# A merge-gate group between each pooled-branch gate group and its pool product

**Profile.** The page is one execution under the profiler, slowest core; times in us unless marked ns, Lnnn a source line. Parts: engine busy times, 40 slices in busy tenths (PEclk is TensorE's granted clock), DMA queues, the critical chain, the costliest instruction groups (busy, mean ns, idle before and its releaser), DMA issues.

```text
span 4050.8 us, 109613 instructions; the slowest of 8 cores (3998.5 to 4050.8 us)
## 1 busy us (share of the span) xinstructions
PE 3517.4 (87%) x45300; PEld 1802.0 (44%) x45300; DVE 2563.1 (63%) x6384; ACT 1709.2 (42%) x3430; POOL 198.4 (5%) x347
## 2 busy tenths in 40 slices
PE   2488888899899999999698996888889999999788
PEld 2244444445455455554343443444444554444333
DVE  4457677766666666664364774677777777776344
ACT  3434444444455455452000443455555565564001
POOL 1000000000000000001000001000000000000010
PEclk9699999999999999999899998999999999999899
DMA  9812111142433343336756444222123232223773
GB/s 227 158 29 45 37 39 38 28 74 63 85 69 78 76 87 71 76 71 123 178 119 135 146 146 78 42 46 50 29 57 61 42 63 50 60 54 60 159 157 146
DMA packets 177298, 339.57 MB, mean 84 GB/s; under 512 B 17920, under 2 KB 126752, under 8 KB 168352
## 3 DMA queue, kind: packets, MB, share of 16 engines
q0 software_dynamic: 75696, 170.81, 26.2%
q1 hardware_dynamic: 88624, 149.16, 11.4%
q10 hardware_dynamic: 12480, 12.58, 1.1%
HBM read 431.96 MB, written 71.32 MB: 124 GB/s over the span
## 4 chain that ended last, share of the span: by engine, by line
PE 69%; DVE 9%; ACT 8%; issue 6%; DMA 5%; POOLq 1%; ACTq 1%; another core or an unknown queue 1%; POOL 0%; DVEq 0%; SPq 0%
PE pb L107 49%; PE pF L107 10%; PE pR L107 9%; DMA big<-w_ada 2%; DMA big<-yabT 2%; PE pR L110 2%; DVE big L1656 2%; ACT big L1162 2%; ACT big L1164 2%; POOLq L540 1%; ACT big L1081 1%; ACTq L1255 1%; DMA big<-w_in 1%; ACT big L1080 1%
## 5 line engine op out<-in xcount | busy, mean ns | idle before, releaser
L107 PE MATMUL pb<-big 128*128 128x512 bf16 (+3 forms) x10608 | 2491.3, 381 | 264.3 <-ACT big L1166 64.5
L107 PEld LDWEIGHTS pb<-big 128*128 128x128 bf16 (+1 forms) x10608 | 952.5, 99 | 1389.0 <-issue 273.5
L107 PE MATMUL pF<-big 64*64 64x64 bf16 (+2 forms) x16104 | 603.8, 210 | 13.5 <-DVE big L1414 6.1
L107 PE MATMUL pR<-big 64*64 64x64 bf16 (+1 forms) x13080 | 494.4, 204 | 61.2 <-DVE big L1510 21.0
L107 PEld LDWEIGHTS pF<-big 64*64 64x64 bf16 (+1 forms) x16104 | 383.5, 110 | 222.4 <-issue 91.2
L107 PEld LDWEIGHTS pR<-big 64*64 64x64 bf16 (+1 forms) x13080 | 319.3, 110 | 310.3 <-issue 204.1
L1637 DVE TENSOR_TENSOR big<-big 128x512 f32<-128x512 f32 x224 | 155.0, 692 | 243.1 <-ACT big L1171 177.4
L1457 DVE SCALAR_TENSOR_TENSOR big<-pR,big 128x64 bf16<-128x64 f32 x512 | 143.3, 280 | 223.0 <-PE pR L107 217.3
L1080 ACT ACTIVATE big<-pF 128x512 bf16<-128x512 f32 x256 | 152.3, 595 | 278.2 <-PE pF L107 278.0
L1428 DVE TENSOR_TENSOR big<-pF,big 128x512 bf16<-128x512 f32 x256 | 176.2, 688 | 133.9 <-PE pF L107 132.4
L1268 ACT ACTIVATE big<-pb 128x512 f32<-128x512 f32 x50 | 29.6, 593 | 497.3 <-PE pb L107 495.7
(11 more groups left out here) (215 smaller groups left out, 3583.4 us busy)
## 6 DMA issues: line engine op xcount, KB each, us to landing
big<-w_in POOLq DMA_DIRECT2D x162, 512.0 KB, 6.2
big<-w_ada POOLq DMA_DIRECT2D x96, 512.0 KB, 9.1
big<-x SPq DMA_DIRECT2D x32, 1024.0 KB, 9.8
sgT<-big SPq DMA_DIRECT2D x192, 128.0 KB, 2.4
big<-sgT SPq DMA_DIRECT2D x192, 128.0 KB, 6.0
big<-w_out POOLq DMA_DIRECT2D x32, 512.0 KB, 24.9
xmid<-big SPq DMA_DIRECT2D x16, 1024.0 KB, 5.0
yabT<-big SPq DMA_DIRECT2D x96, 128.0 KB, 2.0
```

The costliest lines, as they stand in the source:

```text
L107: return self._carry(self.e.matmul(out, lhsT, rhs, start=start, stop=stop))
```

**Starting point.**

| | before |
|---|---|
| time, median of 2 runs | 4,069.71 us (4,044.56 to 4,094.85) |
| profiled execution, its own time | 4,052.38 us |
| its span, slowest core (core 1) | 4,050.8 us |
| TensorE matmul busy | 3,517.4 us (87%) |
| VectorE busy | 2,563.1 us (63%) |
| ScalarE busy | 1,709.2 us (42%) |
| DMA q0, share of 16 engines | 26.2% |
| mean granted TensorE clock, core 1 | 0.949 of full speed |

**Reference program.**

```python
h = rmsnorm(x, g_pre[l]) * (1.0 + scale[:, None]) + shift[:, None]
proj = h @ w_in[l]
u_a, z_a, shifted, gate_a, gate_b = jnp.split(proj, split_in, axis=-1)
pooled = causal_multiscale_pool(u_a)          # windows 2, 4, 8, 16
y_a = jnp.einsum('bsgc,gcd->bsgd', pooled, w_pool[l]).reshape(bsz, s, POOL_WIDTH)
y_a = y_a * pool_scale[l] * jax.nn.silu(z_a)
...
merged = (jax.nn.sigmoid(gate_a) * (y_a @ w_br_a[l])
          + jax.nn.sigmoid(gate_b) * (y_b @ w_br_b[l]))
out = merged @ w_out[l]
x = x + gate[:, None] * rmsnorm(out, g_post[l])
```

**Modification.** In both layers the first 8 merge-gate items are taken out of the list behind the pooled branch. A group of one of them follows each `z` group, ahead of the `q` group of the same block. The conditioning items (`a`), two behind each merge-gate item in layer 0, keep their places.

```diff
         for g in range(4):
             its += [("u", g, 0), ("u", g, 1), ("z", g, 0), ("z", g, 1)]
+        mixed = 8
         ad = [(0, j) for j in range(32, 48)] + [(1, j) for j in range(48)] if l == 0 else []
         for c in range(32):
-            its.append(("g", c, 0))
+            if c >= mixed:
+                its.append(("g", c, 0))
             its += [("a", la, j) for (la, j) in ad[2 * c:2 * c + 2]]
...
                 dl.append(Group(kind, l, tb, item=it, a=a_, b=b_))
                 if kind == "z":
+                    if tb == tbs[0]:
+                        items.append((l, "g", 2 * a_ + b_, 0))
+                    dl.append(Group("g", l, tb, item=len(items) - 1, a=2 * a_ + b_))
                     dl.append(Group("q", l, tb, item=it, a=a_, b=b_))
```

**Estimate beforehand.** TensorE was taken to bound the two stages the diff touches. The terms -47 + 17 + 36 = +6 us, added to the profiled 4,052 us, gave 4,058 us, in a range of 4,015 to 4,100 us.

**Effect.** New time over old: 1.0045, so close to no change.

| | before | after |
|---|---|---|
| median over all runs | 4,083.63 us (42 runs) | 4,070.04 us (43 runs) |
| after / before, undisturbed runs | | 1.0045 (95%: 1.0034 to 1.0055) |
| profiled execution, its own time | 4,052.38 us | 4,062.16 us |
| its span, slowest core | 4,050.8 us (core 1) | 4,060.6 us (core 0) |
| main stage of layer 0, median of 8 cores | 1,750.3 us | 1,755.3 us |

The kernel became 0.45% slower, some 18 us.

A forecast was written before the change was run, and what follows sets the result against it.

The forecast's parts named there:

- Step 1: Main stages, pooled branch: waits on the pooled gate's eviction (40.0 us) and the pool product's own (7.0 us) go, 47 us gained.
- Step 2: Main stages: the next gate group waits behind a merge-gate tanh, 0.35 us at each of 48 places, 17 us lost.
- Step 3: Layer 0's main stage: 16 conditioning items in a row, 14 tile loads of 3.26 us, 10 us hidden, some 36 us lost.
- Its rival: Layer 0's row: loads go nearly one by one at 7.8 us, 99 us of stall, some 4,120 us; no chance of its own.
- The step that failed: Both main stages: no product is added; beyond the wait terms, only the row left in layer 0 was costed, 36 us.

**Why the prediction missed: the time was in its range, its direction was not.**

**The main cause.** The change is 0.45% slower (some 18 us) for two reasons. In layer 0, 16 conditioning groups that it leaves in a row eat what the mixing gains; in layer 1 the mixing makes the stage longer by itself. Layer 0's main stage takes 1,750.3 us before and 1,755.3 after. With the same mixing and the 16 groups in pairs behind the pooled-input items it takes 1,727.5, and with only the pairs there and nothing mixed 1,750.3: so the mixing gains 22.8 us and the row costs 27.8. Without any mixing the row cost 20.9 us (1,771.2), and beside the row the mixing gained 15.9; the sizes depend on what else is in place, but by either reading the row takes all that the mixing gives. Layer 1's main stage goes from 1,279.8 to 1,288.7 us, and mixing in layer 1 alone gave 1,290.8 and a ratio of 1.0017 (1.0005 to 1.0028). The two stages sum to 5.0 + 8.9 = +13.9 us, near the measured 18.

**Step 1, 47 us of eviction waits go: too much.** The prediction let the waits on the pooled gate's eviction (40.0 us) and on the pool product's own (7.0 us) vanish. On the same core the first fell to 11.6 us, and the second rose to 9.6. Some 26 us went, 21 less than put down. This term alone is off by more than the whole sum.

**Step 2, 17 us of new waits on the tanh: right in total only.** They rose from 14.8 to 32.9 us, by 18.1. The prediction took 0.35 us for each of 48 places. Of these 32 lie in layer 0 and 16 in layer 1, which makes 11 and 6 us. It was 6.8 (8.1 to 14.9) and 11.4 (6.7 to 18.1), so the agreement is luck.

**Step 3, the row costs 36 us: the mechanism right, the size at least 8 too large.** The prediction reckoned 14 loads of 3.26 us with 10 us hidden. The trace has 12 waits and a tile every 3.22 us; the waits sum to 30.5 us, and with the pairs apart the stage is 27.8 us shorter. Its rival, loads nearly one by one at 7.8 us each, did not come: three to four were in flight, and each landed after 11.4 us. The prediction did not count the clock. From 1,090 to 1,140 us the granted clock was 0.52, near the level of 1.2 GHz; but little wide work lay there, and the 12 wide products behind the row lost about 1.5 us (4.26 against 2.76). The Trainium skill, "TensorE: Matmul & The Clock Gate", section "HAM oscillation — how this bites in real kernels", describes short bursts of matmuls with waits on DMA between them that take the clock back to the lower level. The trace agrees in part: through such waits, 2.0 to 3.4 us with 0.58 us of products between, the clock stayed at 0.50, but on this core it had fallen at 1,092 us, 4 us before the first of them.

**The step that failed: the whole effect of the mixing was put down as those waits, with no term for what it costs to take the gates forward.** The prediction said that no product is added and costed only what the 8 merge-gate items leave behind in layer 0. Its terms split by layer: of the 47 us, 19.7 lay in layer 1, and less 6 us of tanh they forecast layer 1 to be 14 us shorter. It became 8.9 us longer. The eviction waits there gave back 12.8 us and not 19.7 (18.4 + 1.3 to 3.8 + 3.1), the tanh took 11.4 and not 6, and two waits of the scan, which the change doesn't touch, took 11: on the group norm's output 18.3 to 26.6 us, on its square 4.7 to 7.4 (all medians of the eight cores). These three changes make +9.6 us; the other waits moved by a few us both ways, some 5 us down in all, so this list is not a closed account. With the gates taken forward but put behind the pool product the stage took 1,303.0 us, 25 more than before on the same cores. In their place between gate and pool product it took 1,290.0 on these cores, 12 more. The place between gave its 13 us, as the prediction's mechanism says, but taking the gates forward costs twice that. What in it costs stays open. The growth of the waits on the group norm's output lies from 2,620 to 2,870 us, where the gates now stand (0.5 to 9.1 us), and not in the later part to which pooled groups were pushed back.

**The closeness was luck.** In layer 0 the same terms gave -27 + 11 + 36 = +20 us, and the stage grew by 5. The forecast was 15 us too high there and 23 us too low in layer 1, and the two errors made a sum of +6 that stands near the measured +14 of the two stages.

**The figure.** The sum was +6 us on the profiled execution's 4,052 us. The 4,058 us that came of it lies below the 4,069.71 us given as the median of before, which was the middle of only two runs (4,044.56 and 4,094.85). So the figure read as no change or slightly faster, while the change is slower by an amount clear of its interval. The range and the high chance of within 2% held.

**What to carry to other kernels.**

When items are taken out of an interleaved list, look at what they kept apart: here 8 gates kept 8 pairs of weight-hungry, product-poor groups apart, and 16 loads in a row at 3.2 us each undid a gain of 16 to 23 us. Ask as well what the groups that are taken forward do to the work around their new place, even where nothing is added. A wait hidden by a group between is worth less than its sum in the wait list, since the group between brings its own eviction wait: here 47 us of waits were to go, 26 went, and 18 came back on the tanh. Make the sum for each stage by itself: two errors that cancel in the total do not cancel there.

**What the runs showed of the hardware.**

- With three to four tiles in flight the queue delivered one every 3.22 us, close to its mean over 700 us before the change (27.9% of 700 us for 60 tiles, 3.26 us each), while the time from issue to landing grew from 7.8 to 11.4 us. The time to landing grew with the tiles in flight; the spacing set the cost.
- The granted clock fell from 1.00 to 0.50 at 1,092 us on core 1 after the change, before the first wait on a tile, while TensorE did one-column products and small 64x64 products with pauses of 0.4 to 0.9 us. With waits of 2 to 3.4 us and 0.58 us of one-column products between, it stayed at 0.50; it was back at 1.00 at 1,140 us, in the first wide products behind the row.
- The same program's main stages repeat closely in layer 1 where they are unchanged (1,279.5, 1,279.8 and 1,279.8 us, medians of 8 cores), less so in layer 0 (1,748.1 and 1,750.3 us), while cores of one execution differ by up to 16 us in layer 1's (1,268 to 1,284 us before). Medians by stage told apart what the slowest core's time could not.
